# Rotations on GpSimd, map steps between the powers, twelve homes for modulation rows and Toeplitz transfers over two queues in a streaming-encoder block on eight cores

**Profiler page.** The page is one execution under the profiler, slowest core; times in us unless marked ns, Lnnn a source line. Parts: engine busy times, 40 slices in busy tenths (PEclk is TensorE's granted clock), DMA queues, the critical chain, the costliest instruction groups (busy, mean ns, idle before and its releaser), DMA issues.

```text
span 534.6 us, 10309 instructions; the slowest of 8 cores (526.1 to 534.6 us)
## 1 busy us (share of the span) xinstructions
PE 471.8 (88%) x3510; PEld 399.1 (75%) x3510; DVE 347.2 (65%) x731; ACT 218.8 (41%) x363; POOL 84.3 (16%) x85
## 2 busy tenths in 40 slices
PE   4599989769999897597979975899999999999993
PEld 0266746559777883277838865799999999999993
DVE  4887464798589799960301128677878776676754
ACT  1362554811565223114633343444443444444434
POOL 2000000000000698404564650000000000000000
PEclk9889998979999998869789997899999999999997
DMA  8997431311210809536787730167777566556502
GB/s 240 312 313 228 150 119 42 116 41 40 76 44 4 196 24 294 167 64 216 260 246 265 277 129 29 63 253 262 239 250 252 184 205 191 193 169 187 161 1 79
DMA packets 28579, 87.97 MB, mean 165 GB/s; under 512 B 6832, under 2 KB 7984, under 8 KB 28016
## 3 DMA queue, kind: packets, MB, share of 16 engines
q1 hardware_dynamic: 27952, 86.79, 51.4%
q10 hardware_dynamic: 576, 0.52, 0.3%
HBM read 82.98 MB, written 1.05 MB: 157 GB/s over the span
## 4 chain that ended last, share of the span: by engine, by line
PE 69%; DVE 12%; issue 5%; DMA 5%; SPq 4%; ACT 3%; DVEq 1%; ACTq 0%
PE bank L1737 12%; PE bank L1334 10%; PE bank L1336 10%; PE bank L1335 10%; PE bank L1440 5%; PE bank L1441 4%; PE bank L1447 4%; SPq L420 4%; PE bank L1536 3%; PE bank L1344 2%; PE bank L1387 2%; DMA mod_raw<-w_adr 2%; DMA w_raw<-units 2%; PE bank L1499 1%; DMA b_in<-ssm 1%
## 5 line engine op out<-in xcount | busy, mean ns | idle before, releaser
L506 ACT CAST w_h<-w_raw 128x1024 fp32r<-128x1024 f32 x82 | 84.8, 1048 | 66.0 <-PE bank L1336 49.3
L1334 PE MATMUL bank<-h_h,w_h 128*128 128x258 f32 (+1 forms) x352 | 100.1, 284 | 8.8 <-DVE h_l L1278 8.8
L1336 PE MATMUL bank<-h_h,w_l 128*128 128x258 f32 (+1 forms) x352 | 99.6, 283 | 0.0
L1335 PE MATMUL bank<-h_l,w_h 128*128 128x258 f32 (+1 forms) x352 | 99.4, 282 | 0.0
L1022 DVE TENSOR_TENSOR w_l<-w_raw,w_h 128x1024 fp32r<-128x1024 f32 x66 | 79.8, 1221 | 19.5 <-ACT w_h L506 19.3
L1334 PEld LDWEIGHTS bank<-h_h,w_h 128*128 128x128 f32 x352 | 67.3, 191 | 9.7 <-issue 9.7
L1335 PEld LDWEIGHTS bank<-h_l,w_h 128*128 128x128 f32 x352 | 67.4, 191 | 0.0
L1336 PEld LDWEIGHTS bank<-h_h,w_l 128*128 128x128 f32 x352 | 66.9, 190 | 0.0
L1440 PE MATMUL bank<-wu_h,x_h 128*128 128x512 f32 x120 | 52.0, 433 | 5.1 <-ACT x_h L450 3.1
L1737 PE MATMUL bank<-hid_h,w_h 128*128 128x256 f32 x176 | 50.5, 287 | 2.4 <-DVE w_l L1022 2.4
L1737 PE MATMUL bank<-hid_h,w_l 128*128 128x256 f32 x176 | 50.4, 287 | 0.0
(11 more groups left out here) (317 smaller groups left out, 920.3 us busy)
## 6 DMA issues: line engine op xcount, KB each, us to landing
w_raw<-units SPq DMA_DIRECT2D x82, 512.0 KB, 4.8
mod_raw<-w_adr SPq DMA_DIRECT2D x24, 512.0 KB, 9.5
ada<-w_adr SPq DMA_DIRECT2D x16, 512.0 KB, 10.6
x_raw<-xu SPq DMA_DIRECT2D x16, 512.0 KB, 4.7
mod_raw<-w_ada SPq DMA_DIRECT2D x8, 512.0 KB, 5.7
x_own<-xo SPq DMA_DIRECT2D x2, 1120.0 KB, 8.3
wu_raw<-wu SPq DMA_DIRECT2D x4, 512.0 KB, 18.4
it_swapped<-it SPq DMA_DIRECT2D x4, 512.0 KB, 7.3
```

The lines of the kernel that those rows point to most:

```text
L506: A.copy(wh[u % NH][:], raw[u % NR][:]).then_inc(ring_hi, 1)
L1334: T.matmul(out, sh, mh, start=first, stop=False)
L1335: T.matmul(out, sh, ml, start=False, stop=False)
L1336: return T.matmul(out, sl, mh, start=False, stop=last)
```

**Timings so far.**

- median of 3 runs: 539.11 us (539.07 to 540.53)
- the profiled execution's own time: 536.16 us
- its span (first to last instruction of the slowest core): 534.6 us
- PE busy in the span: 471.8 us (88%)
- DVE / ACT / POOL busy: 347.2 / 218.8 / 84.3 us
- HBM read: 82.98 MB

**Task.**

```python
mod = jax.nn.silu(c) @ w_ada + b_ada
sh1, sc1, gt1, sh2, sc2, gt2 = jnp.split(mod, N_MOD, axis=-1)
h = modulate(rms_norm(x, g_norm_mix), sh1, sc1)
z_in = h @ w_in
u, p = z_in[..., :SSM_WIDTH], z_in[..., SSM_WIDTH:]
y = jax.nn.gelu(s5_mixer(u, ...))          # x_t = Lambda x_(t-1) + B u_t ; Re(C x) + D u
val, gate = jnp.split(y @ w_glu + b_glu, 2, axis=-1)
y_ssm = val * jax.nn.sigmoid(gate)
y_pool = multiscale_pool(p, w_pool, b_pool, pool_scale)   # trailing windows 2, 4, 8, 16
mixed = jnp.concatenate([y_ssm, y_pool], axis=-1) @ w_out
x = x + gt1[:, None, :] * mixed
h = modulate(rms_norm(x, g_norm_ffn), sh2, sc2)
v, g = jnp.split(h @ w_up, 2, axis=-1)
g = causal_dwconv(g, w_conv, b_conv)
x = x + gt2[:, None, :] * ((jax.nn.silu(g) * v) @ w_down)
```

**Patch.**

`rotations` moves from DVE to POOL, where it begins after the last power. POOL keeps step 8 of `cl`; steps 0 to 3 move to DVE as `early_map`, behind rounds 4, 6, 7 and 8 of the powers, with a second copy of the raw map, `c_in0`, that SP loads after tile 11. Zeroing `tm` moves to ACT. `response` moves ahead of the first `mac_sums` on PE. The Toeplitz DMAs are split: quarters 0 and 1 on SP, quarters 2 and 3 on ACT's queue. `mod_raw` gets twelve homes (`MAC_AT`, and `MAC_SLOT` says which block goes where); SP's order changes with that, and `xo` moves behind block 12. The low halves of units 4 to 19 and `mix_low` move from POOL to DVE. `bias_rows` and ACT's `bias_row` move one tile earlier, `bias_row` ahead of the tables. `x_low(9)` moves ahead of `unit_low(3)` and the window of tiles 4 to 7; `diagonal` moves ahead of the states. POOL's windows 8 and 16 wait for `x_ready` 2. Banks and some semaphores are renamed or shared.

```diff
+MAC_AT = (122.75, 126.75, 101.75, 105.75, 109.75, 133.75, 137.75, 141.75, 145.75, 45.25, 49.25, 24.5)
+MAC_SLOT = (9, 10, 0, 1, 2, 3, 4, 11, 0, 1, 2, 3, 4, 5, 6, 7, 8, 0, 1, 2, 3, 4, 5, 6)
...
+    c_in0 = [at(f"c_in0{i}", 195.75 + 2 * i, [P, G, H]) for i in range(2)]
...
+    def toeplitz(queue, quarters):
+        queue.wait_ge(tm_zero, 1)
+        queue.wait_ge(kern_done, 1)
+        for q in quarters:
+            rows, gs = slice(2 * H * q + H, 2 * H * (q + 1)), slice(G // 4 * q, G // 4 * (q + 1))
+            for s in range(CH):
+                queue.dma_start(tm[s * H:(s + 1) * H, gs, s * H:], kern[rows, :, 0:P - s * H]).then_inc(ld_tm[q], 16)
...
     @block.sync
             load_x(n)
+            if n == 11:
+                sp.wait_ge(p_mm, 4)
+                for i in range(2):
+                    sp.dma_start(c_in0[i][:], I["ssm"][:, 2 + i]).then_inc(ld_c0, 16)
...
+        load_mac(0)
+        load_mac(1)
         sp.wait_ge(flip_mm, NG8)
         sp.dma_start(wpw[:], I["w_pool"]).then_inc(ld_wpw, 16)
         sp.wait_ge(st_red, 8)
-        sp.dma_start(xo[:], I["xo"]).then_inc(ld_xo, 16)
-        for n in range(9):
+        for n in range(2, 7):
             load_mac(n)
...
+        sp.wait_ge(cl_last, 1)
+        sp.wait_ge(cl_rest, CL_DVE)
+        load_mac(7)
+        toeplitz(sp, range(2))
         sp.wait_ge(isb_mm, 8)
         sp.wait_ge(kern_mm, 2)
         for u in range(U_GLU, U_GLU + NR):
             load_unit(u)
-        for n in range(9, 13):
+        for n in range(8, 13):
             load_mac(n)
-        sp.wait_ge(cl_ready, CH + 1 - CL_DVE)
-        sp.dma_start(csl2[:], I["c"].to_broadcast([P, D])).then_inc(ld_csl, 16)
-        for macs, u in (((), 8), ((), 9), ((), 10), (range(13, 15), 11), (range(15, 17), 12), (range(17, 19), 13), (range(19, 21), 14),
-                        (range(21, 23), 15), (range(23, 24), 16)):
+        sp.dma_start(xo[:], I["xo"]).then_inc(ld_xo, 16)
+        sp.wait_ge(y_mm, 8)
+        for n in range(13, 17):
+            load_mac(n)
+        sp.wait_ge(mac_pe, 8)
+        sp.dma_start(csl2[:], I["c"].to_broadcast([P, D])).then_inc(ld_c, 16)
+        for macs, u in (((), 8), ((), 9), ((), 10), (range(17, 19), 11), (range(19, 21), 12), (range(21, 23), 13), (range(23, 24), 14),
+                        ((), 15), ((), 16)):
...
     @block.scalar
             if n == 5:
                 window_root(0)
-                part_columns(0)
...
             if n == 5:
-                bias_row()
+                bias_out()
...
             if n == 4:
+                part_columns(0)
+                bias_row()
                 power_tables()
                 weight_tables()
...
         e_copy(15)
+        act.wait_ge(u_mm, NTILE)
+        A.activation(tm[:].rearrange("p g n -> p (g n)"), ones[:, 0:1].to_broadcast([P, G * P]), ACT.Copy, scale=0.0).then_inc(tm_zero, 1)
...
             A.copy(kern[:, 4 * i:4 * i + 4].rearrange("p r n -> p (r n)"), ps[6 + i][:]).then_inc(kern_ev, 1)
+        toeplitz(act, range(2, 4))
         part_rows(1)
...
     @block.gpsimd
-        for tau in range(CH - CL_DVE):
-            out_step(tau)
-        pool.wait_ge(u_mm, NTILE)
-        Q.memset(tm[:], 0.0).then_inc(tm_zero, 1)
-        out_step(CH)
+        pool.wait_ge(t_flip, 16)
...
+        for lev in range(len(DOUBLE)):
+            rotations(lev, turn_tmp)
...
         for w, win in enumerate(WINDOWS):
+            if w == 2:
+                pool.wait_ge(x_ready, 2)
...
-        for t in range(KS):
-            unit_low(U_GLU + t)
...
     @block.vector
+        unit_low(2)
         own_low(1)
-        unit_low(2)
+        x_low(9)
         unit_low(3)
...
-        x_low(9)
         u_out(6)
...
+        behind = {1: [(x_low, 11)], 3: [(x_low, 12)], 4: [(early_map, 0)], 5: [(window_start, 8, 12)],
+                  6: [(window_end, 8, 12, 4), (u_out, 8), (x_low, 13), (early_map, 1)],
+                  7: [(u_out, 9), (early_map, 2)], 8: [(u_out, 10), (early_map, 3)], 9: [(x_low, 14), (u_out, 11)], 11: [(window_start, 12, 14)],
...
         u_out(15)
+        dve.wait_ge(u_ev, NTILE)
+        diagonal()
         dve.wait_ge(it_ready, CH)
...
         out_maps()
-        diagonal()
-        dve.wait_ge(t_ready, 16)
...
-        for lev in range(len(DOUBLE)):
-            rotations(lev, turn_tmp)
-            if lev == DIAG_LEVEL:
-                diagonal_in()
+        dve.wait_ge(rot_ready, 2)
         V.memset(decay[:, :, 0:1], 0.0)
         V.tensor_copy(decay[:, :, 1:], rad8[:].unsqueeze(2).to_broadcast([P, G, NST]))
+        diagonal_in()
...
-        mod_out(0)
+        for t in range(KS):
+            unit_low(U_GLU + t)
...
         for t in range(KS):
+            if t:
+                unit_low(U_OUT + t - 1)
             dve.wait_ge(sig_r, t + 1)
...
+            mix_low(t, 5 + t)
         dve.wait_ge(ld_xo, 32)
+        mod_out(0)
...
     @block.tensor
-                between[4] = [(shift_columns,)]
+                between[4], between[KD + 3] = [(shift_columns,)], [(bias_rows,)]
             if n == 5:
-                between[3], between[7] = [(bias_rows,)], [(bias_spread,)]
+                between[1] = [(bias_spread,)]
...
```

More of the change, by code:

```diff
@@ L795, in _, with rotations @@
[L795 to L806 removed]
+        def rotations(lev, tmp):
+            w = 1 << lev
+            src, dst = slice(0, w), slice(w, 2 * w)
+            cw, sw = (t[:, DOUBLE[lev], :].unsqueeze(2).to_broadcast([P, G, w]) for t in (cs, sn))
+            t1, t2 = (t[:, :, 0:w] for t in tmp)
+            TT(ec[:, :, dst], ec[:, :, src], cw, ALU.mult)
+            TT(t1, es[:, :, src], sw, ALU.mult)
+            TT(es[:, :, dst], es[:, :, src], cw, ALU.mult)
+            L(TT(t2, ec[:, :, src], sw, ALU.mult))
+            ends = [TT(ec[:, :, dst], ec[:, :, dst], t1, ALU.subtract), TT(es[:, :, dst], es[:, :, dst], t2, ALU.add)]
+            if lev == len(DOUBLE) - 1:
+                for end in ends:
+                    end.then_inc(rot_ready, 1)
+            else:
+                L(ends[1])
@@ new lines, in _ @@
+        pool.wait_ge(t_flip, 16)
+        pool.wait_ge(sq_row, NTILE)
+        pool.wait_ge(u_mm, NTILE)
+        Q.tensor_copy(ec[:, :, 0], cs[:, DOUBLE[0]])
+        L(Q.tensor_copy(es[:, :, 0], sn[:, DOUBLE[0]]))
+        for lev in range(len(DOUBLE)):
+            rotations(lev, turn_tmp)
+        pool.wait_ge(ld_c, 32)
+        pool.wait_ge(cl_first, CH - CL_DVE)
+        for i in range(2):
+            gs = slice(i * G // 2, (i + 1) * G // 2)
+            out = cl[:, gs, CH, :]
+            L(TT(out, c_in[0][:, gs], x9[:, CH, gs].unsqueeze(2).to_broadcast([P, G // 2, H]), ALU.mult))
+            L(TT(map_tmp[:], c_in[1][:, gs], y9[:, CH, gs].unsqueeze(2).to_broadcast([P, G // 2, H]), ALU.mult))
+            last = TT(out, out, map_tmp[:], ALU.add)
+            if i == 0:
+                L(last)
@@ L807, in _ @@
+        last.then_inc(cl_last, 1)
+        pool.wait_ge(cl_rest, CL_DVE)
+        pool.wait_ge(cl_last, 1)
         pool.wait_ge(pt_ready, 1)
```

240 lines of the change are left out of this document (87 added, 153 removed).

**Predicted.** Bound: the middle's chain of diagonal, Toeplitz issues, units and modulation wait before the projection. Projection at 266.1 instead of 284.2 gains 18.1 us; 536.16 becomes 518.1, plus 2.95 to the median: 521.0 us, range 513 to 530.

**Outcome.** Faster: a run takes 2.4% less time than it did.

| | before | after |
|---|---|---|
| executions, median | 539.1 us (first three runs) | 526.8 us (526.28 and 527.25) |
| ratio, 95% interval | | 0.9758 (0.9719 to 0.9796) |
| on the 539.1 us of before | | 526.1 us (524.0 to 528.1), 13.0 less |
| forecast | | 521.0 us, range 513 to 530 |

In some executions, the profiled one of the changed kernel among them, some cores (there 6 and 7) show a lower granted clock and a longer span; executions that this made clearly longer are left out of medians and ratios, and rows are read on cores that were spared.

What follows compares the result with a forecast made beforehand.

Steps and rivals of the forecast that it cites:

- The tiles: Tiles up to the states: bias +1.8, moved `x_low(9)` -2.2, early maps +3.8; states begin 3.4 us later together.
- The bias: Bias products and row moved ahead of the tables and tile 5's `x_h`: +1.8 us, bounds -2.0 and +3.8.
- the early maps: Twelve DVE operations between the powers, 8.2 us partly covered by idle time: +3.8 us, bounds 0 and +8.2.
- The kernel rows: From the output maps' end at 211.0, 4.0 us to the complete kernel: 215.0 against 220.93.
- The two queues: Toeplitz transfers, sixteen issues on each queue side by side: 10.6 us, SP free for units at 225.6, not 242.3.
- the first rival: The two Toeplitz queues take turns, so no halving: gain 7.6, 531.5 us; chance 0.13.
- The stream: SP's transfers from 225.6 up to unit 8, 9.0 MB at 316 GB/s: unit 8 lands at 255.7, projection at 266.1.
- The other branch: `y_within`, y groups, pooling products, then GLU from 247 to 250: ends at 263 to 266, meeting the transfer branch.
- The third: Rival: POOL's pooling sums hold the GLU, which ends at 270: gain 14, 525 us; chance 0.10.
- a sign of being wrong: Listed under what would show the forecast wrong: the GLU waiting for POOL; no size given.
- The fifth: Rival: PE waits at the flips of powers, its clock falls to 1.2 GHz from 131 to 180 us; chance 0.05.
- The carry-over to the median: From the profiled execution, forecast at 518.1 us, to the median of the runs: 2.95 us added, giving 521.0.

Runs made afterwards that it cites:

- experiment 7: Changed kernel without map steps between the powers, all eight on VectorE behind the states, second raw-map copy not loaded: ratio 0.9867, 531.9 us.
- experiment 2: Changed kernel with ScalarE's two copies of the kernel rows ahead of its two copies of the turned states' columns: ratio 0.9736, 524.9 us.
- experiment 3: Changed kernel with all 32 Toeplitz transfers on SP again, none on ScalarE's queue: two executions of 535.8 and 536.5 us, no ratio.
- experiment 1: Changed kernel with units 8 to 10 sent directly behind modulation block 12, ahead of blocks 13 to 16 and the own tokens: ratio 0.9671, 521.4 us.
- experiment 10: Changed kernel with the rotations back on VectorE behind the output maps: no ratio; compared cores' spans 521.3 to 526.6 us, in the change 521.3 to 526.0.
- experiment 11: Changed kernel with the high and low halves of units 8 to 10 behind the GLU's four gatings: ratio 0.9745, 525.4 us.

**Why the prediction was right, and where its size was off.**

The bound was read rightly, and the range held the time; the gain was put 5 us too high. By its steps, core 5 of the change beside the forecast:

| step | forecast | measured |
|---|---|---|
| states begin | 183.3 | 183.3 |
| output maps end | 211.0 | 211.3 |
| kernel rows complete | 215.0 | 218.7 |
| SP free for units | 225.6 | 229.2 |
| unit 8's high half begins | 255.7 | 264.6 |
| GLU begins | 247 to 250 | 250.8 |
| projection begins | 266.1 | 275.2 |

**The tiles** came out in sum, with errors that cancel, and the equal 183.3 is partly chance: it sets the slowest core beside the slowest, while core by core the states begin 2.1 to 7.1 us later than before, 4.7 in the mean, for the 3.4 of the forecast. The bias cost 3 us at the own tokens' norm (own spreading at 88.1 for 85.2 on the slowest cores), not 1.8; `x_low(9)` gave back its 4.3 us wait, and at the pooling products both kernels stood at 118.4 to 118.7; the early maps cost what was put down, 3.8 against 3.7 to 4.4 [experiment 7].

**The kernel rows** are the first term that was mis-sized: 4.0 us from the maps' end to the complete kernel were put down, and 7.4 passed. The step took it that with the rotations gone the diagonal "no longer queues"; it overlooked that ACT's copies of the kernel rows stand behind `z_copy`, and those behind two groups of PE that `response` had just been moved ahead of. That order is worth some 2.2 us [experiment 2]; the rest is `response` itself. On cores 1, 3 and 4 it took 2.9 to 3.6 us, behind a wait of 2.2 us for the maps and at a granted clock of 0.50 (1.2 GHz; core 1, 209.3 to 212.5), where before it took 1.95 at 1.00. On core 5 it took 4.2, with a stop of 1.83 in it that the profile puts down to nothing:

```profile
211.40 1.69 PE L1571 MATMUL bank<-cl,it 128*32 128x128 f32 x50 [0.34 <-DVE cl L1027]
214.92 0.64 PE L1571 MATMUL bank<-cl,it 128*32 128x128 f32 x14 [1.83 <-issue]
```

(Timeline of PE, core 5.) Where this stop comes from is not shown, but the traces point one way. On all 26 cores, over all runs, on which these 64 matmuls stop for more than 0.3 us, they stop behind the 50th, and go on 0.8 to 1.6 us after a 16 KB packet of the DMA queue named "instruction" has landed (on core 5 at 213.59, and PE goes on at 214.92). That speaks for instructions that come late; no run varied it.

**The two queues** were right to a few tenths: 10.24 and 10.50 us for 10.6, and experiment 3 rules out the first rival. The Trainium skill ("DMA: Bandwidth & Descriptors", "Issuing engines are not separate DMA queues") says that several issuing engines save only the time to start the transfers, usually small beside the transfers. What is saved here is that time, but here it is not small: with 32 transfers of 8 to 64 KB it is worth some 9 us of the end [experiment 3]. The lock in the generator of descriptors that the Trainium skill states ("Perfetto Trace Analysis", "DMA Instruction — HWDGE (DVE, Sync)") was not to be seen at this rate: 0.64 and 0.66 us an issue on two queues, 0.66 to 0.68 on one.

**The stream** is the second term: 30.1 us from the first unit's issue to unit 8's landing were put down, 35.4 passed on core 5 and 32.3 on core 3. The rate once it ran, 319 GB/s, is the one assumed. The start is not, and here a row was misread: the 8.26 us at 243.30 are the way of one unit, not the time of four. The rows of core 7 before, issues on SP and the last two casts on ACT:

```profile
242.33 2.88 SPq L345 DMA_DIRECT2D w_raw<-units  x4
251.69 1.05 ACT L506 CAST w_h<-w_raw 128x1024 fp32r<-128x1024 f32 x1 [0.95 <-DMA w_raw<-units]
253.13 1.03 ACT L506 CAST w_h<-w_raw 128x1024 fp32r<-128x1024 f32 x1
```

From the first issue to the landing of the fourth unit, at 252.80, 10.5 us passed. With 10.5 in place of 8.26 the sum gives 32.3, which is what core 3 took; core 5 took 3.1 more. In the first 4 us behind the first issue the stream had 117 GB/s on core 7 before, and after it 76 on core 5 and 192 on core 3. Whether the other cores' transfers cause that spread was not tried. The 3.4 and 5.3 us of the two terms make up 8.7 of the 9.1 us by which the projection is late on core 5. That this stream is what counts was right: experiment 1 moves it and gains 4.7 us, and experiment 10 moves VectorE's path back by 5 to 7 and loses nothing on the cores compared. The other branch was right too: in experiments 1 and 11 the GLU ends at 262 to 267 us, about the forecast's 263 to 266; as the stream came 9 us late, the two did not meet.

**The rivals.** The third, pooling sums, was real but small: 2.7 us of wait, which the prediction had named as a sign of being wrong, hidden behind unit 8 and worth perhaps 3 once that was early (the intervals overlap). The fifth, lower clock in the tiles, did not come: 1.00 from 150 to 175 us, though PE was busy only 21.2 of those 25 us.

**Luck.** The carry-over to the median (2.95 us) was wrong as well, in the other direction: after, spans and times of the counted executions are some 1.6 us apart, so an error of 9.5 us in the span, 516.5 against 526.0, shows as 5 in the time. With the carry-over as put down, core 5's span would have meant 530.5 us, outside the range; that the range held is in part this cancellation.

**What to carry to other kernels.**

When a wait for issuing goes, add up the bytes that stand in the queue ahead of the next thing that is needed, and move those nobody waits for behind it: one reorder of transfers gained a third as much again as the whole change. Read every engine's order behind a moved step, too: moving TensorE's `response` up left ScalarE's copies of its result behind work that had just become later. A queue on another engine is not free either: ACT stood some 10.5 us issuing, and what its order held behind that came later. And parts of a change have no price of their own: two queues were worth 4 us alone on the kernel before and 9 with the rest of the change, and the changed order with five homes lost 23.
